# The loop over the experts of a decoder trunk, written out on four engines

## The diff under test

On each of the four engines the loop over experts 1 to 6 is replaced by six calls of the same function in Python, so that the program holds their instructions one after the other. The expert number is then a Python integer, and every wait value, address and column number in the six experts is a constant. The function itself, the order of the work, the buffers and the semaphores stay. The same is done in the second pass, which is program text that runs only on overflow.

```diff
--- before.py
+++ after.py
@@ -968,9 +968,8 @@
 
             def items(p):
                 item(NE * p, 0, True, False)
-                with pe.Fori(0, NE // 2 - 1) as m:
-                    for u in range(2):
-                        item(m * 2 + (NE * p + 1 + u), 1 - u, False, False)
+                for e in range(1, NE - 1):
+                    item(NE * p + e, e % 2, False, False)
                 item(NE * p + NE - 1, 1, False, True)
             passes(pe, items)
 
@@ -1010,9 +1009,8 @@
                         sp.dma_start(dst, src).then_inc(full(raw_slot(c)), 16)
 
                 item(NE * p, 0, True, False)
-                with sp.Fori(0, NE // 2 - 1) as m:
-                    for u in range(2):
-                        item(m * 2 + (NE * p + 1 + u), m * 2 + (1 + u), False, False)
+                for e in range(1, NE - 1):
+                    item(NE * p + e, e, False, False)
                 item(NE * p + NE - 1, NE - 1, False, True)
             passes(sp, items)
 
@@ -1406,9 +1404,8 @@
                 if p:
                     pass_start(p, range(AHEAD))
                 item(NE * p, 0, True, False)
-                with act.Fori(0, NE // 2 - 1) as m:
-                    for u in range(2):
-                        item(m * 2 + (NE * p + 1 + u), 1 - u, False, False)
+                for e in range(1, NE - 1):
+                    item(NE * p + e, e % 2, False, False)
                 item(NE * p + NE - 1, 1, False, True)
             passes(act, items)
             act.wait_ge(sem("x_final"), 1)
@@ -1982,9 +1979,8 @@
                     for c in range(AHEAD):
                         low_e(NE * p, c)
                 item(NE * p, 0, True, False)
-                with dve.Fori(0, NE // 2 - 1) as m:
-                    for u in range(2):
-                        item(m * 2 + (NE * p + 1 + u), 1 - u, False, False)
+                for e in range(1, NE - 1):
+                    item(NE * p + e, e % 2, False, False)
                 item(NE * p + NE - 1, 1, False, True)
             passes(dve, items)
             dve.sem_inc(sem("x_final"), 1)
```

## The computation

```python
def _moe_swiglu(h, router, w_gate, w_up, w_down):
    logits = (h @ router).astype(jnp.float32)
    top_vals, top_idx = lax.top_k(logits, TOP_K)           # 2 of 8
    gates = jax.nn.softmax(top_vals, axis=-1)
    combine = jnp.sum(jax.nn.one_hot(top_idx, N_EXPERTS) * gates[..., None], axis=-2)
    y = jnp.zeros(h.shape, jnp.float32)
    for e in range(N_EXPERTS):                             # 8 experts, D_FF_EXPERT = 3584
        y = y + combine[..., e:e + 1] * (silu(h @ w_gate[e]) * (h @ w_up[e])) @ w_down[e]
    return y
```

## The kernel as it stood

| | |
|---|---|
| time, median of 3 runs | 1587.59 us (1586.38 to 1588.27) |
| profiled execution, its own time | 1585.94 us |
| its span in the trace | 1584.2 us, mean granted clock 0.976 |
| TensorE matmul busy | 1493.5 us, 94% |
| VectorE busy | 1174.1 us, 74% |
| ScalarE busy | 980.4 us, 62% |
| moved by DMA | 430.59 MB, mean 272 GB/s |

### One profiled run, no edit

The page is one execution under the profiler, slowest core; times in us unless marked ns, Lnnn a source line. Parts: engine busy times, 40 slices in busy tenths (PEclk is TensorE's granted clock), DMA queues, the critical chain, the costliest instruction groups (busy, mean ns, idle before and its releaser), DMA issues. The chain is left out here.

```text
span 1584.2 us, 20021 instructions
## 1 busy us (share of the span) xinstructions
PE 1493.5 (94%) x7647; PEld 1248.5 (79%) x7647; DVE 1174.1 (74%) x1065; ACT 980.4 (62%) x843; POOL 8.0 (1%) x12
## 2 busy tenths in 40 slices
PE   4998899996999889999999999999999999999995
PEld 4776788885988678888888878888878888888884
DVE  4565454444666678889889879889888888988983
ACT  4444444344445467777777667677767677777762
POOL 1000000000000000000000000000000000000000
PEclk9999999997999889999999999999999999999998
DMA  8342265553434388999999899999999999999971
GB/s 307 109 132 84 88 225 176 193 194 107 134 134 134 106 314 330 340 372 351 346 373 359 311 370 358 339 360 375 334 359 336 361 327 383 358 331 373 360 290 41
DMA packets 149161, 430.59 MB, mean 272 GB/s; under 512 B 9865, under 2 KB 32698, under 8 KB 149050
## 3 DMA queue, kind: packets, MB, share of 16 engines
q1 hardware_dynamic: 146128, 426.80, 74.6%
q10 hardware_dynamic: 2930, 2.39, 0.5%
HBM read 428.11 MB, written 1.05 MB: 271 GB/s over the span
## 5 line engine op out<-in xcount | busy, mean ns | idle before, releaser
L1794 DVE TENSOR_TENSOR hi_lo_e<-raw,hi_lo_e 128x2048 fp32r<-128x2048 f32 x168 | 384.5, 2290 | 103.0 <-ACT hi_lo_e L1305 102.2
L1794 DVE TENSOR_TENSOR hi_lo<-raw,hi_lo 128x2048 fp32r<-128x2048 f32 x168 | 380.8, 2287 | 34.4 <-ACT hi_lo L1305 34.2
L1305 ACT ACTIVATE hi_lo_e<-raw 128x2048 fp32r<-128x2048 f32 x168 | 321.8, 1918 | 107.1 <-PE work L503 59.2
L1305 ACT ACTIVATE hi_lo<-raw 128x2048 fp32r<-128x2048 f32 x168 | 322.3, 1920 | 86.6 <-PE work L503 54.7
L501 PE MATMUL work<-hi_lo,xt 128*128 128x512 f32 x776 | 309.4, 399 | 6.0 <-DVE hi_lo_e L1794 4.5
L503 PE MATMUL work<-hi_lo,xt 128*128 128x512 f32 x776 | 303.8, 392 | 0.0
L502 PE MATMUL work<-hi_lo,xt 128*128 128x512 f32 x776 | 303.8, 392 | 0.0
L336 DVE TENSOR_TENSOR hi_lo<-raw,hi_lo 128x2048 fp32r<-128x2048 f32 x69 | 157.8, 2291 | 138.7 <-ACT hi_lo L330 138.7
L330 ACT ACTIVATE hi_lo<-raw 128x2048 fp32r<-128x2048 f32 x69 | 131.6, 1911 | 120.9 <-PE work L503 63.1
L501 PEld LDWEIGHTS work<-hi_lo,xt 128*128 128x128 f32 x776 | 146.5, 189 | 36.5 <-issue 6.2
L503 PEld LDWEIGHTS work<-hi_lo,xt 128*128 128x128 f32 x776 | 146.5, 189 | 31.1
(11 more groups left out here) (265 smaller groups left out, 1844.8 us busy)
## 6 DMA issues: line engine op xcount, KB each, us to landing
raw<-in_w_gate_moe SPq DMA_DIRECT2D x112, 1024.0 KB, 7.0
raw<-in_w_up_moe SPq DMA_DIRECT2D x112, 1024.0 KB, 7.0
raw<-in_w_down_moe SPq DMA_DIRECT2D x112, 1024.0 KB, 6.7
raw<-in_w_in_c SPq DMA_DIRECT2D x32, 512.0 KB, 4.3
raw<-in_w_in_ab SPq DMA_DIRECT2D x24, 512.0 KB, 8.6
raw<-in_w_gate_ffn SPq DMA_DIRECT2D x22, 512.0 KB, 4.0
raw<-in_w_up_ffn SPq DMA_DIRECT2D x22, 512.0 KB, 5.1
raw<-in_w_down_ffn SPq DMA_DIRECT2D x22, 512.0 KB, 4.0
```

The costliest lines, as they stand in the source:

```text
L1305: nc.scalar.activation(ring_slot(c)[0], raw[:, raw_slot(c), :], ACT.Copy).then_inc(sem("split_hi"), 1)
L1794: nc.vector.tensor_tensor(low_, raw[:, raw_slot(c), :], high_.bitcast(F32), ALU.subtract).then_inc(sem("split_lo"), 1)
```

## Expected

The prediction took TensorE to bound the kernel where the change acts, with DMA close behind. Two jumps back at 4.0 us each made 1587.6 - 8.0 = 1579.6 us, forecast as 1580 us, 8 times in 10 between 1576.5 and 1585.

## Measured

The kernel now needs 0.67% less time.

| | before | after |
|---|---|---|
| runs of one session, median | 1586.99 us (1586.3 to 1588.27, 4 runs) | 1576.93 us (1575.22 to 1579.78, 4 runs) |
| ratio after to before | | 0.9933, 95% interval 0.992 to 0.9945 |
| a later session, more runs | 1584.39 us (1582.25 to 1589.05, 17 runs) | 1578.98 us (1575.1 to 1580.64, 6 runs) |
| ratio there | | 0.9958, interval 0.9942 to 0.9974 |
| profiled execution, span | 1584.2 us | 1577.9 us |

The change made the kernel faster. In the first session the medians lie 10.1 us apart. In the second they lie 5.4 us apart, and the ratio there, which isn't the quotient of the two medians, makes it 6.6 us (0.42% of 1584.39). The forecast was 1580 us. All ranges leave out one execution of the kernel before in a third session, which took 2176.81 us at a mean granted clock of 0.654.

The account below looks back on a forecast made before the run.

Parts of the forecast that it names:

- TensorE bounds the stage: Expert stage: TensorE's windows are full at clock 1.00, with DMA close behind at a share of 0.96 to 0.99.
- waits by register cost nothing: Expert loop: register-valued waits cost nothing the end sees, as long as the engines feeding the ring stay five chunks ahead.
- TensorE's own two turns back: TensorE's loop over experts: it stands still 4.5 us over two times; written out, both pauses go and nothing is added.
- the releaser that the trace names: At TensorE's pauses the trace names VectorE; the forecast discounted it, as the weight load says "issue" and the chunk lay ready.
- TensorE fetching its program after the jump: At TensorE's turns back: the forecast's reading of the pause; at the first, a matmul comes 2.36 us late.
- 4.0 us for each jump, 8.0 us for both: TensorE's two turns back: 2.36 us late plus 1.7 us of lowered clock at the first; 4.0 us taken for each.
- the sum: Whole kernel: 1587.6 us less 8.0 us for TensorE's two jumps gives 1579.6 us.
- the fall of the clock: After TensorE's first turn back: eight matmuls take 3.50 us where full clock takes 1.82, costing another 1.7 us.
- The predicted 1580 us: Time of the whole kernel after the change, 8 times in 10 between 1576.5 and 1585 us; chance of faster 0.86.
- Late chunks: Expert stage: DMA must feed it without the rests of the pauses, and a late chunk may give back 1 or 2 us.
- The strongest rival: Straight code: TensorE waits for program elsewhere or DMA falls behind; 1588 or up to 1592 us; no chance of its own.

## Review

### Why the prediction was right in its mechanism and too small in its size

Prices are read below from the stretch of the experts: the time in one trace from TensorE's second chunk of expert 0 to near the end of expert 7. It took 977.3 us before the change and 969.0 us after it.

**That TensorE bounds the stage, and that waits by register cost nothing: right.** With the code written out on all four engines, but the number of the expert still in a register, the stretch took 968.1 us and the kernel 1577.43 us. The sequencer of TensorE runs some microseconds ahead of the array (3.7 us at the first turn of the kernel before), and its register operations of 32 ns each vanish in that lead.

**That the gain is TensorE's own two turns back, not the releaser that the trace names: right, and this is the main cause of the outcome.** With TensorE alone written out the kernel took 1576.24 us and the stretch 968.6 us, the whole gain. With TensorE's loop alone put back it took 1583.6 us, and both pauses were there. The branch back held TensorE's sequencer for 6.04 and 6.13 us in the kernel before; the matmuls already queued covered all but 2.2 and 2.3 us. The trace names VectorE as releaser of the first matmul behind each pause, while the weight load beside it says "issue". It names VectorE even where VectorE has no loop and TensorE has, and where VectorE kept its loop and TensorE had none, there was no pause.

**That the pause is TensorE fetching its program after the jump: borne out.** At each of seven turns back, in five kernels, TensorE's sequencer went on 2.5 to 2.8 us behind an instruction fetch. With a single turn TensorE could stop again a little later, and then its work came back 2.3 and 2.5 us behind a further fetch.

**"4.0 us for each jump, 8.0 us for both": near for the pair of traces, wrong as a price; this step failed.** The stretch shrank by 8.3 us between the two traces. But the sum took the fall of the clock (eight matmuls 0.43 us apart instead of 0.23, some 1.7 us) as part of each turn. In the trace with TensorE's loop alone the clock stayed at full speed behind both pauses, and two turns cost 4.8 us together. A single turn in another place cost 6.8 us, since TensorE stopped a second time behind the head of the loop; the same turn, moved by 40 instructions, cost 2.5 us.

**The predicted 1580 us: 3.1 us too long, mostly by a term that the sum left out.** The sum let the time of the whole program shrink by the two turns and nothing else, and so put the scatter of the stages ahead of the experts at nothing; the low end of the range, 1576.5 us, left it little room. Of the 3.1 us, 0.4 lie between its own sum (1579.6 us) and the forecast, 0.6 the median before (1587.59 us then, 1586.99 us with a fourth run), 0.3 the stretch (8.3 against 8.0 us), and the remaining 1.8 us lie outside the stretch. There the two traces show no gain: the rest of the span was 606.9 us before and 608.9 us after. A second trace of the changed kernel has 607.0 us there, with the same stretch of 969.0 us. Its runs went from 1575.1 us, at a mean granted clock of 0.983, to 1580.64 us, at 0.977, and those of the kernel before from 1582.25 to 1589.39 us; the longer runs mostly have the lower clock. The scatter had been read from three runs within 1.9 us, and two of the first four runs of the changed kernel lay below 1576.5 us. A later session gave a gain of 5.4 us between medians, so the first session lies above the 8.0 us of the sum and this one under it. That the 1.8 us are scatter is the likeliest reading, but no trace shows a run of 1575 us, and it stays open.

**Late chunks, set against the sum with "1 or 2 us": none came.** TensorE has no wait between 610 and 1500 us in the kernel after, with DMA busy for 0.98 of that time.

**The strongest rival, that straight code six experts long starves the sequencer or DMA: wrong.** Instruction fetches run at the same pace in straight code as inside the loop (7 against 8 in the 200 us from 700 us on), and no pause appears elsewhere.

What the runs show of the fetches, taken together: about 250 matmuls and weight loads of TensorE for each fetch in straight code, a branch of 5.3 to 6.1 us where it goes back and of 83 ns where it leaves the loop, and, in the kernel with a single turn, a second pause behind the head of the loop that vanished when the loop was moved by 40 instructions and came back at the same instruction when it was moved by 256. Why the second pause goes and comes with the place of the loop is not shown.

### What to carry to other kernels

Where TensorE bounds a stage, look at the branch on its own sequencer before you count the loop as free: here each turn back showed as 1.4 to 2.3 us of idle TensorE array, sometimes with a second pause (3.10 and 0.93 us) and a slower clock (half for 3 to 3.5 us) behind it, and writing the loop out took all of it away. Register-valued waits were not worth removing by themselves: the stretch took 968.1 us with them and 969.0 us without. An idle row that names a releaser is a thing to test: here it named VectorE even where VectorE had no loop left. Where "issue" stands on the weight load beside it, look at the sequencer.

### What the runs showed of the hardware that was not expected

- A branch back held TensorE's sequencer for 5.26 to 6.13 us in five kernels. On SyncE the record of the branch is 50 ns, but its next instruction came 5.2 us later. That cost nothing: with SyncE's loop kept and TensorE written out the stretch of the experts took 968.6 us, against 969.0 us with both written out:

```profile
L1013 SPq COMPARE_BRANCH  x1: 50/50/50, 902.1 to 902.1; - x1
L1013 SPq FUSED_REGOPS  x1: 68/68/68, 907.3 to 907.3; - x1
```

- On ScalarE and VectorE the same turn took 0.3 us (927.7 to 928.0 and 929.7 to 930.0 us). So the price is not that of a branch as such: TensorE's own took 83 ns where it leaves the loop, and 5.26 to 6.13 us back, where the fetch is in it.
- The price of a turn depends on where the loop lies in the program: a loop that turns back once, with the same work, cost 6.8, 2.5 and 4.0 us (975.8, 971.5 and 973.0 us against 969.0 us) when it was moved by 0, 40 and 256 instructions. Unmoved, TensorE stopped for 1.42 us at the turn and 3.10 us a little later; moved by 256, for 2.10 and 0.93 us. The second instruction fetch came 6.8 us behind the first in the one and 4.4 us in the other; why it came later there is open.
- The granted clock was at half for 3 to 3.5 us after pauses of 2.2 and 2.3 us and after one of 3.1 us; it was not after pauses of 1.6, 1.8 and 2.1 us. Each was seen in one or two traces, so no more is made of it than that a pause of this length can cost another 1.7 us.
